# A feature-sharded float32 decoder trunk: joined pieces at the input, the mask and the end of a layer, and a quarter of the value columns multiplied behind the last key head

### Which function is being tuned?

```python
D_MODEL, SEQ, N_HEADS, HEAD_DIM, D_FF, PLE_DIM = 1024, 512, 8, 64, 2816, 256
qkv = rmsnorm(x, g) @ w_qkv                      # q, k, v: 1024 columns each
q, k: 8 heads x 2 components x 64;  v: 8 heads x 128
s = einsum('bhcqd,bhckd->bhcqk', q, k) * HEAD_DIM ** -0.5
s = where(causal, s, -inf)
a = softmax(s);  w = a[:, :, 0] - lam * a[:, :, 1]
o = einsum('bhqk,bhkv->bhqv', w, v)
h = x + (rmsnorm(o, sub_g) * (1 - lambda_init)) @ w_o
h = h + (silu(gate) * up) @ w_down               # gate, up: conv of rmsnorm(h) @ w_up
h = h + sigmoid(rmsnorm(h) @ w_ple_gate) * (p @ w_ple_proj)
```

### Which lines change?

- The values are cut in three: columns 0 to 511 (two units, as before), 512 to 767 (one unit) and 768 to 1023 (one unit, `late_v`). The last is multiplied behind the last key head, in four pieces of 128 tokens, between the scores, transposes and outputs of the last heads. `STAGE_ENDS` follows it.
- The second value unit is split in quarters, as the first was, and its products go piece by piece. The first unit's quarters and `xT` are laid out in one block each in HBM; units 2 and 3 are loaded ahead of the small inputs.
- The mask leaves TensorE: VectorE adds it, scales, and takes the minimum in one instruction, into `e`; ScalarE's exponential reads that. The scores of a head's two components alternate on TensorE.
- Output heads are gathered as 4, 2, 2 in place of 4, 3, 1; the fillers of TensorE (`keep_warm`) in this stretch are gone.
- The last three `down` units are multiplied column half by column half, staggered; the second embedding product moves ahead of the first gate, and some fillers go.

```diff
-    add("v", 4)
+    add("v", 3)
     add("q", 4)
     add("k", HEADS // 2)
+    add("late_v", 1)
     add("proj0", 1)
...
-STAGE_ENDS = (None, FIRST["k"] + HEADS // 2 - 1, FIRST["wo"] + 3)
+STAGE_ENDS = (None, FIRST["late_v"], FIRST["wo"] + 3)
...
+        V_COLUMNS = (slice(0, HALF), slice(HALF, HALF + 256), slice(HALF + 256, D))
+
+        def value_out(part, t):
+
+            if part == 2:
+                return bank[(2, 4)[t % 2]][:, 0:256]
+            return bank[((2, 3, 4, 5), (0, 1, 6, 7))[part][t]][:, 0:V_COLUMNS[part].stop - V_COLUMNS[part].start]
...
-                sp.dma_start(x_raw[:, k, :], xT[:, k, :]).then_inc(x_in[k], 16)
+                sp.dma_start(x_raw[:, k, :], xT[k, :, :]).then_inc(x_in[k], 16)
                 if k < KH:
-                    at = slice(k * 512, (k + 1) * 512)
-                    sp.dma_start(raw(0)[:, at], weights[0, :, at]).then_inc(first_in[k] if k < KH - 1 else raw_in[0], 16)
+                    sp.dma_start(raw(0)[:, QUARTERS[k]], quarter_of(0, k)).then_inc(first_in[k] if k < KH - 1 else raw_in[0], 16)
             load(1)
+            load(2)
+            load(3)
...
-                    at = slice(k * 512, (k + 1) * 512)
                     act.wait_ge(first_in[k] if k < KH - 1 else raw_in[0], 16)
-                    act.activation(high(0)[:, at], raw(0)[:, at], ACT.Copy).then_inc(first_hi if k < KH - 1 else hi_done, 1)
-            splits(FIRST["v"] + 1, 0)
+                elif k == KH:
+                    act.wait_ge(raw_in[1], 16)
+                unit, at = k // KH, QUARTERS[k % KH]
+                act.activation(high(unit)[:, at], raw(unit)[:, at], ACT.Copy).then_inc(hi_done if k % KH == KH - 1 else first_hi, 1)
             for k in range(KT):
                 if k >= 2:
                     act.wait_ge(acc_done, k - 1)
                 act.activation(sq[:, k % 2, :], x_raw[:, k, :], ACT.Square).then_inc(sq_done, 1)
-                if k == KH:
+                if k == 1:
                     splits(FIRST["v"] + 2, 0)
...
             def exponentials(hd):
-                act.wait_ge(neg_done, hd + 1)
-                if hd >= 1:
-                    act.wait_ge(w_done, hd)
                 for c in range(2):
-                    act.activation(e[:, c, :], bank[4 + 2 * (hd % 2) + c][0:T0, :], ACT.Exp, scale=ATTN_SCALE,
+                    act.wait_ge(masked_done, 2 * hd + c + 1)
+                    act.activation(e[:, c, :], e[:, c, :], ACT.Exp, scale=-1.0,
                                    bias=negmx[:, 2 * hd + c:2 * hd + c + 1],
                                    accum_out=sums[:, 2 * hd + c:2 * hd + c + 1]).then_inc(exp_done, 1)
...
             def maxima(hd):
                 dve.wait_ge(s_mm, hd + 1)
+                if hd == 0:
+                    dve.wait_ge(mask_in, 16)
+                else:
+                    dve.wait_ge(w_done, hd)
                 for c in range(2):
-                    dve.tensor_reduce(mx[:, 2 * hd + c:2 * hd + c + 1], bank[4 + 2 * (hd % 2) + c][0:T0, :], AX_X,
-                                      ALU.max).then_inc(max_done, 1)
-                dve.wait_ge(max_done, 2 * hd + 2)
-                pair = slice(2 * hd, 2 * hd + 2)
-                dve.tensor_scalar(negmx[:, pair], mx[:, pair], -ATTN_SCALE, None, ALU.mult).then_inc(neg_done, 1)
+                    dve.tensor_tensor_reduce(out=e[:, c, :], in0=bank[4 + 2 * (hd % 2) + c][0:T0, :], in1=mask_sb[:, :], scale=-ATTN_SCALE,
+                                             scalar=-MASKED, op0=ALU.add, op1=ALU.min,
+                                             accum_out=negmx[:, 2 * hd + c:2 * hd + c + 1]).then_inc(masked_done, 1)
...
+            value_low(2, 0)
+            maxima(HEADS - 1)
+            output_gained(0)
             output_low(0)
-            maxima(HEADS - 1)
+            value_low(2, 1)
+            differences(HEADS - 1)
             turned_low(HEADS - 2)
-            splits(FIRST["wo"] + 2, 0)
-            differences(HEADS - 1)
+            output_normed(1)
+            splits(FIRST["wo"] + 1, 0)
+            value_low(2, 2)
             turned_low(HEADS - 1)
-            output_normed(1)
             output_gained(1)
+            output_low(1)
+            value_low(2, 3)
+            splits(FIRST["wo"] + 3, 0)
             output_normed(2)
-            output_low(1)
             output_gained(2)
             output_low(2)
...
+            def value_quarter(unit, part, t):
+
+                tok = slice(t * P, (t + 1) * P)
+                for k in range(KT):
+                    wc = slice(k * 256, (k + 1) * 256)
+                    pe.matmul(value_out(part, t), x_hi[:, k, tok], high(unit)[:, wc], start=k == 0, stop=False)
+                    pe.matmul(value_out(part, t), x_hi[:, k, tok], low(unit)[:, wc], start=False, stop=False)
+                    last = pe.matmul(value_out(part, t), x_lo[:, k, tok], high(unit)[:, wc], start=False, stop=k == KT - 1)
+                last.then_inc(v_mm, 1)
+
+            for half in range(2):
+                unit = FIRST["v"] + half
+                for kk in range(KH):
+                    pe.wait_ge(xkey_lo, half * KH + kk + 1)
+                    if kk < KH - 1:
+                        pe.wait_ge(first_lo, half * (KH - 1) + kk + 1)
+                    else:
+                        pe.wait_ge(*ready(unit))
                     for t in range(TT):
...
+            unit = FIRST["v"] + 2
+            pe.wait_ge(*ready(unit))
+            for t in range(TT):
+                if t == 1:
+                    sums_of_keys()
+                if t == TT // 2:
+                    pe.wait_ge(key_rms, 1)
+                    pe.wait_ge(key_var, 1)
+                value_quarter(unit, 1, t)
+            pe.wait_ge(v_mm, 2 * TT)
+            pe.nop().then_inc(unit_done, 1)
...
+                dsts = [bank[4 + 2 * (hd % 2) + c][0:T0, :] for c in range(2)]
+                dims = [slice(c * HEAD_DIM, (c + 1) * HEAD_DIM) for c in range(2)]
                 for c in range(2):
-                    dst = bank[4 + 2 * (hd % 2) + c][0:T0, :]
-                    dims = slice(c * HEAD_DIM, (c + 1) * HEAD_DIM)
-                    pe.matmul(dst, ident_r[:, :], mask_r[:, :], start=True, stop=False)
-                    pe.matmul(dst, q_hi[dims, hd, :], k_hi[dims, hd % 2, :], start=False, stop=False)
-                    pe.matmul(dst, q_hi[dims, hd, :], k_lo[dims, hd % 2, :], start=False, stop=False)
-                    last = pe.matmul(dst, q_lo[dims, hd, :], k_hi[dims, hd % 2, :], start=False, stop=True)
+                    pe.matmul(dsts[c], q_hi[dims[c], hd, :], k_hi[dims[c], hd % 2, :], start=True, stop=False)
+                for c in range(2):
+                    pe.matmul(dsts[c], q_hi[dims[c], hd, :], k_lo[dims[c], hd % 2, :], start=False, stop=False)
+                for c in range(2):
+                    last = pe.matmul(dsts[c], q_lo[dims[c], hd, :], k_hi[dims[c], hd % 2, :], start=False, stop=True)
                 last.then_inc(s_mm, 1)
...
             wo = FIRST["wo"]
+            late = FIRST["late_v"]
+            pe.wait_ge(*ready(late))
+            pe.wait_ge(k32_done, HEADS)
+            value_quarter(late, 2, 0)
             scores(HEADS - 1)
-            pe.wait_ge(k32_done, HEADS)
-            embedding(0, T0, 0)
-            pe.wait_ge(exp_done, 2 * HEADS - 2)
+            pe.wait_ge(masked_done, 2 * HEADS - 2)
             output_turned(0)
-            embedding(0, T0, 1)
-            keep_warm(wo, 0, 6)
+            value_quarter(late, 2, 1)
             turn_weights(HEADS - 2)
             outputs(HEADS - 3)
+            pe.wait_ge(vlo_done, 2 * TT + 1)
+            value_quarter(late, 2, 2)
+            output_turned(1)
+            turn_weights(HEADS - 1)
+            pe.wait_ge(vlo_done, 2 * TT + 2)
+            value_quarter(late, 2, 3)
+            pe.wait_ge(v_mm, 3 * TT)
+            pe.nop().then_inc(unit_done, 1)
+            pe.wait_ge(vlo_done, 2 * TT + 3)
+            embedding(0, T0, 0)
+            pe.wait_ge(vlo_done, 3 * TT)
+            embedding(0, T0, 1)
+            pe.wait_ge(masked_done, 2 * HEADS)
+            outputs(HEADS - 2)
+            outputs(HEADS - 1)
...
             wo_product(0)
-            outputs(HEADS - 2)
-            keep_warm(wo + 1, 5, 4)
-            turn_weights(HEADS - 1)
-            wo_product(1, {1: lambda: outputs(HEADS - 1), 3: lambda: output_turned(1)})
-            output_turned(2)
-            wo_product(2, {KH - 1: lambda: pe.wait_ge(olo_done, 3)})
+            wo_product(1, {2: lambda: output_turned(2)})
+            wo_product(2, {KH - 2: lambda: pe.wait_ge(olo_done, 3)})
             wo_product(3, {1: lambda: turn_residual("ffn0", 0)})
...
+                        down(i - DOWN_LAG, 0)
+                        if i == BLOCKS - 1:
+                            turn_up(BLOCKS - 1)
+                        down(i - DOWN_LAG, 1)
+                last = BLOCKS - 1
```

(84 more changed lines are left out.)

121 lines of the change are left out of this document (48 added, 73 removed).

### What did one profiled run look like?

How to read it: one execution, slowest core, us unless ns; L and a number is a source line. 1 busy time by engine, 2 the same in 40 slices (tenths; PEclk the granted TensorE clock), 3 DMA queues, 4 the chain that set the end, 5 groups by cost and what they waited for, 6 DMA issues and landing times.

```text
span 446.3 us, 5842 instructions; the slowest of 8 cores (439.7 to 446.3 us)
## 1 busy us (share of the span) xinstructions
PE 392.7 (88%) x1706; PEld 254.7 (57%) x1706; DVE 317.0 (71%) x473; ACT 272.5 (61%) x398; POOL 37.1 (8%) x55
## 2 busy tenths in 40 slices
PE   2849999999999987898999999796989999999590
PEld 2737876767776654554655656464644556565360
DVE  1527939557566756679879889875677969888954
ACT  3457628342532563678777795674748887877643
POOL 0058000000000110220000000014100000000000
PEclk9969999999999998898999999998889999999996
DMA  6999628622020944999999999967369999995001
GB/s 149 280 350 327 238 94 271 200 95 94 1 95 1 317 167 176 289 344 309 313 327 341 349 345 344 365 253 272 117 195 298 297 332 347 341 344 204 0 0 24
DMA packets 16358, 102.73 MB, mean 230 GB/s; under 512 B 2094, under 2 KB 2434, under 8 KB 4486
## 3 DMA queue, kind: packets, MB, share of 16 engines
q1 hardware_dynamic: 16104, 101.21, 67.8%
q0 software_dynamic: 224, 1.16, 1.0%
HBM read 101.84 MB, written 0.26 MB: 229 GB/s over the span
## 4 chain that ended last, share of the span: by engine, by line
PE 65%; DVE 13%; issue 9%; ACT 6%; DMA 3%; SPq 2%; POOL 0%; DVEq 0%; ACTq 0%; POOLq 0%
PE bank L1004 21%; PE bank L1001 8%; DVE w_lo L688 7%; PE bank L1241 7%; PE bank L1147 3%; PE bank L1149 3%; PE bank L1148 3%; DMA w_raw<-weights 3%; PE bank L1042 3%; PE bank L1043 3%; PE bank L1044 3%; ACT w_hi L450 2%; PE bank L1098 1%; PE bank L1029 1%; PE bank L1097 1%
## 5 line engine op out<-in xcount | busy, mean ns | idle before, releaser
L688 DVE TENSOR_TENSOR w_lo<-w_raw,w_hi 128x2048 fp32r<-128x2048 f32 x80 | 181.4, 2286 | 20.4 <-ACT w_hi L450 20.1
L450 ACT ACTIVATE w_hi<-w_raw 128x2048 fp32r<-128x2048 f32 x80 | 151.7, 1907 | 4.0 <-DMA w_raw<-weights 3.7
L1004 PE MATMUL bank<-w_hi,xs 128*84 128x512 f32 (+2 forms) x368 | 131.6, 413 | 6.4 <-DVE w_lo L688 4.6
L1004 PEld LDWEIGHTS bank<-w_hi,xs 128*84 128x84 f32 (+2 forms) x368 | 56.5, 153 | 40.3 <-issue 15.0
L1004 PE MATMUL bank<-w_lo,xs 128*84 128x512 f32 (+2 forms) x192 | 78.0, 406 | 0.0
L1241 PE MATMUL bank<-w_hi,gs 128*84 128x512 f32 (+1 forms) x132 | 50.3, 423 | 4.2 <-DVE gs L900 3.7
L1001 PE MATMUL bank<-w_raw,x 128*66 128x512 f32 (+1 forms) x96 | 43.8, 599 | 0.0
L1042 PE MATMUL bank<-w_hi,x_hi 128*128 128x512 f32 x64 | 26.8, 419 | 15.6 <-DVE w_lo L718 8.0
L1004 PEld LDWEIGHTS bank<-w_lo,xs 128*84 128x84 f32 (+2 forms) x192 | 29.8, 155 | 13.7 <-issue 2.1
L1241 PE MATMUL bank<-w_lo,gs 128*84 128x512 f32 (+1 forms) x88 | 34.6, 394 | 0.0
L612 ACT ACTIVATE u_sb<-bank,small 84x512 f32<-84x512 f32 (+1 forms) x22 | 15.1, 684 | 30.2 <-PE bank L1004 18.1
(11 more groups left out here) (149 smaller groups left out, 510.2 us busy)
## 6 DMA issues: line engine op xcount, KB each, us to landing
w_raw<-weights SPq DMA_DIRECT2D x92, 1024.0 KB, 9.2
x_raw<-xT SPq DMA_DIRECT2D x8, 256.0 KB, 7.6
w_raw<-weights SPq DMA_DIRECT2D x4, 256.0 KB, 7.9
rows_sb<-rows POOLq DMA_DIRECT2D x1, 792.0 KB, 12.7
h<-x_own SPq DMA_DIRECT2D x1, 336.0 KB
x<-xqT SPq DMA_DIRECT2D x1, 336.0 KB, 14.9
h<-h POOLq DMA_DIRECT2D x1, 256.0 KB, 4.1
out<-emb SPq DMA_DIRECT2D x2, 128.0 KB, 2.4
```

What stands on the lines that cost most here:

```text
L450: act.activation(high(m)[:, :], raw(m)[:, :], ACT.Copy).then_inc(hi_done, 1)
L688: dve.tensor_tensor(low(m)[:, :], raw(m)[:, :], high(m)[:, :].bitcast(F32), ALU.subtract).then_inc(lo_done, 1)
L1004: last = pe.matmul(dst, xs[:, k, x_at], part(unit)[:, kk * 512:(kk + 1) * 512], start=k == 0 and i == 0, stop=k == KT - 1 and i == len(way ...
```

### What were the times without the change?

| | |
|---|---|
| median of 3 runs | 447.84 us (447.52 to 478.29) |
| the profiled execution | 448.06 us, span of its slowest core 446.3 us |
| spans of the 8 cores | 439.7 to 446.3 us |
| TensorE busy | 392.7 us, 88% of the span |
| VectorE busy | 317.0 us, 71% |
| ScalarE busy | 272.5 us, 61% |
| mean granted TensorE clock, core 0 | 0.957 |
| moved by DMA | 102.73 MB, mean 230 GB/s |

### What did the forecast say?

TensorE was taken to bound the kernel through the value, query and key stages. The terms summed as 447.8 - 11.5 - 5.8 + 5 - 1.6 = 434; the prediction was 433.5 us, 8 times in 10 between 425 and 441.

### Faster or slower?

New time over old: 0.970, so faster.

The changed kernel takes 435.33 us (median of 4 runs, 434.16 to 435.69). The kernel before, with the one more run that was made beside it, takes 448.5 us (median of 4, 447.52 to 478.29). The run of 478.29 was in a slower state of the chip, in which some executions of any kernel fall; the ratios leave such runs out, and without it the medians are 447.84 and 435.33, 12.5 us apart. The ratio is 0.970, with a 95% interval of 0.9676 to 0.9724: faster by 3.0%, or 13.5 us of 448.5. The profiled execution has core 1 as its slowest, with a span of 434.2 us; the cores lie between 430.0 and 434.2.

What follows compares the result with a forecast made beforehand.

Steps and rivals of the forecast that it cites:

- Quarters of the second value unit give back 3.3 us, and GpSimd's sums take 2 us: Value stage: splitting the second unit in quarters returns 3.3 us of TensorE's 7.60; GpSimd's later sums of squares cost 2 us.
- One unit's columns leave the value stage: 22 us become 12: Value stage: 96 products of 512 columns become 96 of 256, an estimated 0.12 us each, so 22 us become about 12.
- VectorE and ScalarE do not set the pace of the queries: Queries and late values: the forecast assumed VectorE and ScalarE, having lost 12 us of cover, would not set the pace.
- The strong case for slower: VectorE and ScalarE pace queries and late values: the 11.5 us gain vanishes, late products cost their full 12, 452 us.
- Scores: 0.6 us per head for two fewer products, and 1 us in all for overlap: Eight heads' scores: two fewer products at 0.30 us give 4.8 in all; overlap of alternating array halves counted as 1 us.
- about as much again: Scores: possible further gain, about equal to the 4.8 us, if the alternating array halves overlap; 1 us of it counted.
- Behind the last key head 12 us come in and 7 are absorbed: 5 lost: Behind the last key head: 12 us of value products arrive; fillers, mask products and idle absorb about 7, so 5 lost.
- The staggered ends are neutral, since VectorE's splits lead there: Ends of the feed-forward parts: staggering neither gains nor loses time, because VectorE's splits lead there.
- Six fillers for ten give back 1.6 us at the last layer's end: End of the last layer: ten fillers took 4.09 us at the low clock; having six gives back 1.6 us.

### Why the number was right, and which of its steps were not

The prediction was 433.5 us, and 435.33 was measured, inside its range of 425 to 441. That it came so near is partly luck, since its errors cancel: the value stage gained 5.6 us more than forecast and the keys 3.4 more, while the end of layer 0 lost 5.9 us that were not seen, the last layer's end 2.4, the queries 1.6 and the stretch behind the keys 1.0.

**The main cause.** The largest part of the gain comes from the causal mask's product, which left TensorE in the attention scores: it was the full-row product that had kept the two components of a head apart. Before, a head's scores took 2.41 us: two times a mask product over 84 rows and three products over 64 rows. After, the six products over 64 rows take 0.86 us, as long as one component's three took alone: those of rows 0 to 63 and of rows 64 to 127 start in pairs. With a product over 84 rows put back ahead of each component, and all the rest of the change kept, a head took 2.43 us again and the kernel 445.28 us, 10.5 us more than the changed kernel, which itself gained 13.5. The new order, in which the two components' products alternate, is not the cause: with all three products of one component ahead of the other's a head took 0.86 us too, and the kernel 436.07. The Trainium skill, TensorEngine Tiling (Array Packing), on its key properties, says that separate tiles of the array work independently and that a change of the tiling mode drains the array. By that rule a full-row product between the two groups forces them apart; the traces agree, with 0.86 us without one and 2.43 with one. No run here tells a drain from a product that simply has to wait for both halves of the rows.

Three other parts were measured by undoing each alone. The layout of the first inputs in one block each is worth 4.5 us. The value columns behind the last key head are worth 4.9 us, against an end without fillers. The new ends of the feed-forward parts cost 5.7 us. These parts overlap a little in what they free, so the sum is a check and no more: 10.5 + 4.5 + 4.9 - 5.7 = 14.2, against 13.5 measured, which the intervals of the ratios (about 0.003 each, 1.3 us) allow.

Step by step, as the prediction put it:

- *Quarters of the second value unit give back 3.3 us, and GpSimd's sums take 2 us.* The unit's products began 7.0 us earlier (28.71 to 21.68 us). With the layout undone and the quarters kept they began at 24.76, so the quarters with the earlier loads are worth 3.95 us, near the 3.3. The step that failed is a term left out: the reading of `xT` and of the first unit in one block each, which lies in the diff and was given no time. It let the second unit arrive 4.6 us earlier, and the queries start 4.6 us earlier. GpSimd's sums held TensorE for 0.44 us and not 2; with the layout undone they held it for 1.83, so that term was near without the layout.
- *One unit's columns leave the value stage: 22 us become 12.* Right: a product of 256 columns comes 0.12 us after the last (126.33 to 126.45 us behind the key heads), and the stage from the second unit to the queries went from 37.9 to 27.8 us, 10.1 us. But 2.0 of these are another term that the sum did not have: before, TensorE took up the second unit after 7.60 us of standing, at a granted clock of 0.54 until 33 us, and the unit's 48 products took 12.6 us; after, they took 10.65.
- *VectorE and ScalarE do not set the pace of the queries.* Not wholly: TensorE waited 2.10 us for VectorE ahead of the first query product, and the granted clock of the query stage fell from 1.00 to 0.87, which made the queries 1.6 us longer. With the moved columns put back ahead of the queries, the idle was 0.58 us and the queries took 11.1 us again. The strong case for slower, in which VectorE and ScalarE set the pace and 18 us are lost against the forecast, is this effect; here it cost some 3 us.
- *Scores: 0.6 us per head for two fewer products, and 1 us in all for overlap.* The step that failed, by size. By the traces the two mask products had 0.73 us per head, near the 0.6. But the overlap is complete and gives 0.82 us per head, an estimated 6.6 us for eight, where 1 was counted. The key stage, with seven of the eight heads' scores in it, gained 9.2 us and not 5.8; with the overlap the prediction had "about as much again" in hand and took a fifth of it. It also tied the overlap to the alternating order, which brings nothing (436.07 us without it), and not to the mask's product.
- *Behind the last key head 12 us come in and 7 are absorbed: 5 lost.* Near: the stretch from there to the second residual turn went from 31.0 to 37.0 us, 6.0 lost, with the eighth head's shorter scores in it. With the columns put back early TensorE stood 4.73 us in this stretch and then worked at the low clock, which is what the moved products fill.
- *The staggered ends are neutral, since VectorE's splits lead there.* Wrong, and its own reason shows why. VectorE's splits do lead, three of them in a row (6.69 us) ahead of the add that the new, earlier turn of the residual waits for. TensorE stood 4.23 us with no fillers left, and the products behind came at half speed, 0.43 us apart in place of 0.23. With the old ends the kernel took 429.04 us, 5.7 us less; with one of the three splits put behind the add it took 432.62 us, 2.6 us less. The other 3.1 us were not taken apart; in that last kernel TensorE still waited 2.02 us and its products still came 0.43 us apart for 3.7 us. The Trainium skill, TensorE: Matmul & The Clock Gate, Part 1: The HAM clock gate, says that TensorE runs at 1.2 GHz after idling and comes back to 2.4 with work. The trace agrees: after the 4.23 us of idling the granted clock is 0.51 until 276.31 us, the lower level, and 1.00 behind it.
- *Six fillers for ten give back 1.6 us at the last layer's end.* The fillers did shrink, from 4.09 to 2.67 us, but from the turn of layer 1's first `up` unit to the first gate product nothing was gained: 94.25 us before, 94.29 after. The staggered order took it back here too. TensorE stood 1.40 us for a weight split where it had stood 0.46, and the eight products behind its next wait took 3.1 us from the first start to the last, at a granted clock of 0.54, where they had taken 1.7 at 1.00. With the old ends in the changed kernel both are as before (0.47 us, and 0.23 us from one product to the next). The 0.8 us that the layer lost in all lie behind TensorE's last gate product, where the change has no edit: 11.7 us before, 12.5 after, 12.2 with the old ends. Their cause was not looked for, and the spans are of different cores.

Added up, the prediction gave 11.5 gained at the start, 5.8 in the keys, 5 lost behind them and 1.6 gained at the last end: 13.9. Between the two profiled spans it was 17.1 less 1.6, 9.2, 6.0 lost, 5.9 lost at the end of layer 0, 0.8 lost at the last end: 12.0, where the spans differ by 12.1, with rounding.

### What carries over to other kernels?

Before products over half of the array's rows are put in a clever order, look for a full-row product between them: taking it out lets both halves work at once, and here 2.4 us of scores became 0.9. (Gathering the full-row products ahead of the whole group may do as well; it was not tried.) When a product is removed, price what it kept apart as well as its own time, and give every line of a diff a term in the sum, layouts in HBM too. When a transpose or turn is moved forward on TensorE, follow the engine that feeds it: if its queue still has splits ahead of the operand, the earlier turn only makes the wait longer, and the wait can cost the clock too.

### What did the runs show of the hardware that was not expected?

- Products over rows 0 to 63 and rows 64 to 127, with banks of their own, ran in pairs also when all three of one half were issued before all three of the other: 0.86 us for six, with the timeline's rows each holding two of 64 rows. One product over 84 rows ahead of each group brought them back to 2.43 us.
- Transfers of 256 KB from HBM in one block, in place of rows of 2 KB at a stride of 8 or 16 KB, let the unit loaded behind them arrive 4.6 us earlier (18.59 against 23.19 us), and 4.5 us of this reached the end, more than 400 us later.
- VectorE's joined add, scale and minimum over 84x512 from a bank took 0.68 us, and two of them start 0.61 us apart, though each also writes 84x512 elements. The two reductions to the maximum that they replace took 1.28 us together and wrote one element per row. The read of the accumulator, 0.08 us, starts together with the next such instruction and adds nothing:

```profile
76.75 0.68 DVE L811 CUSTOM_DVE_ANT_0 e<-bank,mask_sb 84x512 f32<-84x512 f32 x1
77.36 0.08 DVE L811 DVE_READ_ACCUMULATOR2_ANT small<- 84x1 f32 x1
77.36 0.68 DVE L811 CUSTOM_DVE_ANT_0 e<-bank,mask_sb 84x512 f32<-84x512 f32 x1
```
